# Serial deadlines for the first loads, heavier transposes in the scheduler's model, and an exponential table kept per head pair

**Profiler page.** One profiled execution on the slowest core, in us unless ns is written; L12 is line 12 of the kernel. 1 busy time (PEld: TensorE's weight loads), 2 busy tenths in 40 slices (PEclk: granted clock), 3 DMA queues, 4 the chain that ended last, 5 costly groups with the idle time before them and its releaser, 6 DMA issues.

```text
span 1298.1 us, 27186 instructions; the slowest of 8 cores (1295.1 to 1298.1 us)
## 1 busy us (share of the span) xinstructions
PE 1255.1 (97%) x8145; PEld 596.3 (46%) x8308; DVE 964.7 (74%) x1763; ACT 742.5 (57%) x1090; POOL 508.8 (39%) x768
## 2 busy tenths in 40 slices
PE   5989999999999999999999999999999999999996
PEld 3434444444444444444444444444444444444443
DVE  2479976878777686776867768787776867868487
ACT  5775565655536565565654546565564555656562
POOL 2455442533334342443533424434344323424242
PEclk9999999999999999999999999999999999999999
DMA  9993323312233322323213223123232223232022
GB/s 292 324 252 107 88 72 86 90 42 74 72 84 90 82 67 57 83 75 89 74 42 89 75 83 90 47 69 79 78 90 75 73 58 86 74 86 58 10 74 74
DMA packets 125712, 117.15 MB, mean 90 GB/s; under 512 B 103168, under 2 KB 103168, under 8 KB 125440
## 3 DMA queue, kind: packets, MB, share of 16 engines
q1 hardware_dynamic: 125568, 115.40, 32.3%
HBM read 57.69 MB, written 33.55 MB: 70 GB/s over the span
## 4 chain that ended last, share of the span: by engine, by line
PE 92%; DMA 3%; issue 2%; DVE 2%; ACT 1%; SPq 1%; POOL 0%; DVEq 0%; ACTq 0%; POOLq 0%
PE mm L673 32%; PE sc L673 16%; PE mm L684 13%; PE mm L787 12%; PE sc L1015 6%; PE sc L959 5%; PE sc L787 4%; PE sc L684 4%; DMA xs<-w_in 3%; PE sc L856 1%; DVE xs L617 0%; SPq L587 0%; ACT PT L972 0%; DVE xs L926 0%; DVE tz L744 0%
## 5 line engine op out<-in xcount | busy, mean ns | idle before, releaser
L673 PE MATMUL mm<-xnT,w_in_sb 128*128 128x512 bf16 x2002 | 491.9, 379 | 9.3 <-POOL w_in_sb L511 3.8
L972 ACT ACTIVATE PT<-sc 128x1024 bf16<-128x1024 f32 (+1 forms) x288 | 269.9, 1001 | 122.7 <-PE sc L959 121.9
L673 PEld LDWEIGHTS mm<-xnT,w_in_sb 128*128 128x128 bf16 x2072 | 195.3, 98 | 204.8 <-issue 20.1
L673 PE MATMUL sc<-xnT,w_in_sb 128*128 128x512 bf16 x971 | 242.3, 379 | 1.9 <-DVE tz L744 0.6
L1015 PE MATMUL sc<-vA,PT 128*128 128x65 bf16 x2240 | 203.2, 193 | 5.3 <-DVE PT L999 1.8
L1015 PEld LDWEIGHTS sc<-vA,PT 128*128 128x128 bf16 x2240 | 149.3, 97 | 109.3 <-issue 3.5
L1033 POOL TENSOR_TENSOR pvs<-pvs,rden 128x256 f32<-128x256 f32 x128 | 124.6, 974 | 154.6 <-DVE rden L1032 91.3
L999 DVE TENSOR_TENSOR PT<-PT,etab 128x512 bf16<-128x512 bf16 (+1 forms) x304 | 119.9, 404 | 87.4 <-ACT PT L972 83.3
L684 PE MATMUL mm<-w_in_sb,xnT 128*128 128x512 bf16 x745 | 180.5, 379 | 1.2 <-issue 0.6
L787 PE MATMUL mm<-w_out_sb,yT 128*128 128x512 bf16 x695 | 170.4, 379 | 1.3 <-DVE xs L793 0.3
L673 PEld LDWEIGHTS sc<-xnT,w_in_sb 128*128 128x128 bf16 x1000 | 94.0, 98 | 102.5 <-issue 7.8
(11 more groups left out here) (111 smaller groups left out, 1474.1 us busy)
## 6 DMA issues: line engine op xcount, KB each, us to landing
xs<-x SPq DMA_DIRECT2D x64, 512.0 KB, 5.0
out<-xs SPq DMA_DIRECT2D x62, 512.0 KB, 3.3
xs<-w_in SPq DMA_DIRECT2D x20, 512.0 KB, 12.7
g1bc_sb<-w_in SPq DMA_DIRECT2D x4, 512.0 KB, 13.1
b1bc_sb<-w_in SPq DMA_DIRECT2D x4, 512.0 KB, 14.7
vA<-w_in SPq DMA_DIRECT2D x4, 512.0 KB, 13.8
yT<-ytok SPq DMA_TRANSPOSE x128, 2.3
xnT<-rtab SPq DMA_DIRECT2D x1, 1024.0 KB, 15.2
```

The lines of the kernel that those rows point to most:

```text
L673: P.op("pe", lambda e, i=i, kc=kc: e.matmul(mm[i][:, :], lhsT=w_in_sb[:, kc, c0:c0 + 128], rhs=xnT[:, sl, kc, :], start=(kc == 0), stop=(k ...
L972: P.op("act", lambda e, x=x, sp=sp, w=w: e.activation(out=PT[:, sp, :, 0:w], in_=sc[x][:, :, 0:w], func=AF.Exp, scale=0.125), reads=scr[x] ...
```

**Starting point.**

| what | before |
|---|---|
| time, median of 3 runs | 1300.98 us (1300.01 to 1301.29) |
| the profiled execution's own time | 1299.6 us |
| span of its slowest core | 1298.1 us |
| TensorE matmul busy | 1255.1 us (97%) |
| VectorE, ScalarE, GpSimd busy | 964.7, 742.5, 508.8 us |
| DMA busy share, 0 to 80 us | 0.85 to 1.18 |
| DMA busy share, 100 to 1270 us | 0.24 to 0.29 |
| TensorE busy in the first 20 us | 7.38 us |
| TensorE busy from 70 to 80 us | 6.18 us |
| TensorE busy from 1270 us to the end | 17.81 us of 28 |

**Reference program.**

```python
x = layer_norm(x, ln0_g, ln0_b)
proj = x @ w_in                       # q, k, v, z_a, B, C, h, z_c, 512 columns each
y_att = chunk_attention(q, k, v, rel_bias) * silu(z_a)   # 64-frame chunks, 8 chunks back
y_conv = B * conv3(C * h) * silu(z_c)
h = concat(y_att, y_conv) @ w_out
x = layer_norm(ALPHA * x + h, ln_g, ln_b)
```

**Patch.** Four things. First, the loads of the first block's tiles, of the constants, of the weights and of the second block's tiles are marked as a chain: going backwards through the recorded nodes, each one's latest start is at most the next one's less the next one's time on the stream. Second, a DMA transpose adds 7.6 us per MB to the stream of the scheduler's model, where it added 1.2/0.31 = 3.9. Third, the exponential table, one resource so far, becomes one per head, and the clearing of its corner is done per pair; the multiply by the table waits for its pair's heads only. Fourth, two small things: the last output multiply no longer names the scratch buffer of the squares among its reads, and the set of "slow" units keeps the generators themselves and not only their ids, which another generator can get again once the first is gone.

```diff
+TR_MB = 7.6
+CHAIN = True
...
+        link = 1e9
         for k in range(len(nodes) - 1, -1, -1):
             n = nodes[k]
             if not succ[k]:
                 n["alap"] = min(n["alap"], n["at"] + 60.0, t + 8.0)
             n["alap"] -= n.get("early", 0.0)
+            if n.get("chain"):
+                n["alap"] = min(n["alap"], link)
+                link = n["alap"] - n["mb"] / DMA_MB
...
-                dmaq = max(dmaq, s + 0.15) - n["mb"] * 1.2 / DMA_MB
+                dmaq = max(dmaq, s + 0.15) - n["mb"] * TR_MB
...
         P.dma("sp", lambda e: e.dma_start(out=xs[:, s, :], in_=x_d[n]), "xl%d" % s, writes=["xs%d" % s])
+        if b == 0:
+            P.nodes[-1]["chain"] = CHAIN
...
     P.dma("sp", lambda e: e.dma_start(out=cst[:], in_=cst_d), "cst", writes=["cst"], mb=0.02)
+    P.nodes[-1]["chain"] = CHAIN
...
-                reads=xn1 + ["nrc"], writes=["etab"], us=t_act(256, 1))
-        P.op("pool", lambda e: e.memset(etab[64:128, :, 0:64], 0.0), writes=["etab"], us=0.5)
+                reads=xn1 + ["nrc"], writes=["etab%d" % h], us=t_act(256, 1))
+            if h % 2:
+                P.op("pool", lambda e, h=h: e.memset(etab[64:128, h - 1:h + 1, 0:64], 0.0),
+                     writes=["etab%d" % (h - 1), "etab%d" % h], us=0.2)
...
         P.dma("sp", lambda e: e.dma_start(out=buf, in_=src), "ws_" + br[0], writes=br)
+        P.nodes[-1]["chain"] = CHAIN
...
                         load_tile(1, t)
+                        P.nodes[-1]["chain"] = CHAIN
...
-                reads=yr + ["rstd1_%d" % t, "b1bc", "xs%d" % s, "xhb%d" % (t % 2)], writes=[nm], us=1.28 / wide_ + 0.05 * wide_)
+                reads=yr + ["rstd1_%d" % t, "b1bc", "xs%d" % s], writes=[nm], us=1.28 / wide_ + 0.05 * wide_)
...
-            reads=rs + ["etab"], writes=rs, us=t_dve(2 * n, 2.0) + 0.06)
+            reads=rs + ["etab%d" % (2 * pair), "etab%d" % (2 * pair + 1)], writes=rs, us=t_dve(2 * n, 2.0) + 0.06)
...
-    slow = set()
+    slow = {}
 
     def gated(g):
-        slow.add(id(g))
+        slow[id(g)] = g
         return g
```

**Estimate beforehand.** TensorE, busy for 97% of the span, was taken to set the time, leaving gains only in the first 80 us and behind the last matmul: 2 + 0.3 us, from 1301.0 to 1298.6 us, range 1295 to 1303.

**Effect.** The kernel needs nearly the same time, 0.29% more.

The changed kernel takes 1303.78 us (median) beside 1300.71 us for the kernel before, measured together; the ratio is 1.0029, with a 95% interval from 1.002 to 1.0038. It is slower. In some executions (2 of the 11 of the changed kernel) the cores of one die show a lower granted clock (0.81 to 0.84 where the others have 0.996) and take up to 250 us longer; the ratios and the medians under the experiments leave such executions out, and without them the two medians here are 1303.70 and 1300.36 us. The profiled execution took 1303.66 us, with a span of 1302.1 us on its slowest core (before: 1299.6 and 1298.1 us).

The account below looks back on a forecast made before the run.

Parts of the forecast that it names:

- In the middle, placements of the attention batches may shift, at an expected price of nothing.: Middle of the kernel: attention batches may be placed elsewhere, expected to cost nothing.
- The strongest way to the other side: Transposes pushed behind weights arrive late for the next block's first projections, plus a few small stands per block: 1304 us.
- About 2 us back of the 3.8: Start: loading one w_in block ahead of the transposes wins back about 2 us of TensorE's 3.8 us stand.
- The 0.2 us for the second block's transposes: Start: TensorE stands only 0.2 us for the second block's transposed activations, read as their slack, so they are nearly due.
- The load was not put ahead of the transposes: Start: the scheduler should put the w_in load, which SyncE reached after issuing two transposes, ahead of those transposes.
- The exponential table by pairs: Concerns early multiplies only; given nothing beyond that.
- About 0.3 us: Tail: the dropped read frees about 2 us of the square's wait; VectorE is full, so the end gains about 0.3 us.
- the 2 us for which the square had waited: Tail: ScalarE's square waited for the output multiply that read its scratch buffer; dropping the read frees about 2 us.

**Why the prediction was wrong.**

The prediction was 1298.6 us, faster (2 and 0.3 us off 1301.0 give 1298.7); the kernel takes 1303.78 us beside 1300.71 us, slower, and outside the predicted range of 1295 to 1303. In the median of six cores the start won 1.3 us, the middle lost 4.3 and the tail 0.6.

**Main cause.** In the middle TensorE stood 3.5 us for DMA transposes of the next block's activations, in blocks 3 to 15 (of 16, counted from 0), where the kernel before stood 0. Two things met. First, the chain of deadlines and the heavier transposes turned the scheduler's order: the last two transposes of a block are now issued 1.4 us apart in all of these 13 blocks, where ten had them 3.35 apart, and the last one 3.5 us ahead of its first reader instead of 4.0. What it may land late without TensorE standing fell from 0.6 to 0.1 us. Second, in some blocks a fetch of instructions lies over that transpose, which then lands after 3.8 to 4.8 us (medians of the cores in blocks 4, 12, 13 and 14) instead of 3.1 to 3.3, and TensorE stands for the difference. Of the 3.5 us, 1.9 lie in blocks whose pair the change brought together. The other 1.7, 1.55 of them in block 13, lie in two blocks that were bunched before as well; in block 13 a fetch now falls on the last transpose where none did before.

With both the chain and the heavier transposes undone, the stands fell to 0.16 us, and the fetches too went back to about their old places. With the transposes merely issued some 2 us earlier the stands were 0 in the median of the cores, though fetches still stretched some transposes to 5 us and more. With TensorE's fetches moved by 96 instructions, and nothing else, two of the stands went, that of block 13 among them, and two new ones came elsewhere. So the thin slack and the fetches are shown to make the stands together. No run keeps the old order with the new places of the fetches; how much block 13 would have stood there is not shown (its slack was 0.1 us in the old order too).

**"In the middle, placements of the attention batches may shift, at an expected price of nothing."** This step failed, and it decided the sign. It rested on the middle having no waits to speak of before, which shows that nothing was to be won there, not that nothing was to be lost. The list of waits does not show a slack of 0.6 us. And it was not the attention batches that moved; the scheduler counts the cost of a transpose in every block, so the heavier transposes reach all of them. Even the chain, which marks only loads of the start, turns the order of all later blocks when it is put in alone; how is not shown.

**The strongest way to the other side.** It was named as late transposes for the next block's first projections plus a few small stands per block, 1304 us. That is near to what happened, in size and in place, partly by luck. The reason given was another: transposes pushed behind the weights, which is a matter of the start. There the stand for the second block's transposed activations became smaller (1.7 to 2.1 us on three of six cores before, 0.7 us on three now); the transposes of the later blocks made the loss. With the chain put in alone the named way did come: all six cores stood 0.6 to 2.5 us for the second block's activations, and that kernel took 1310.84 us.

**"About 2 us back of the 3.8" in the start.** The place was right and the size a little off: the start as a whole gained 1.3 us in the median of the cores. But 3.8 us was the stand of one core for a late block of weights; over the six cores with complete records it was 0 to 4.5 us, and it is 2.5 to 3.0 us now. The 0.2 us for the second block's transposes, taken for their slack, was one core's too; on three others it was 1.7 to 2.1 us. The load was not put ahead of the transposes, as the prediction had it; it still left 5.6 us after the first issue of a pair (4.9 before on the same core). Which of the two marks on the scheduler earns the gain is open: in profiles of one execution each, the heavier transposes alone gave a start 0.9 us shorter than the kernel before, the chain alone 2.5 us longer, and neither of them 1.3 us longer, where nothing was expected. The last three ran beside a kernel before that itself took 1.4 us more than with the result, so they are uncertain by about that much. The exponential table by pairs was given nothing, and no run takes it alone.

**"About 0.3 us" in the tail from the dropped read.** Wrong in sign, though the step that was argued nearly held. VectorE is full there, as the prediction read it, so the 2 us for which the square had waited were not worth 2 us; by its new order the last store is issued 0.15 us earlier after the last matmul (7.91 us, before 8.06). What the sum left out is the landing of the stores: freed from the read, the squares run earlier, all output multiplies go behind the other work, and the stores leave bunched, the last four 0.66 us behind a larger one instead of 3.05. The last one lands 2.7 to 3.1 us after its issue instead of 2.1 to 2.4, and the tail grew from 10.55 to 11.18 us. With the read put back into the changed kernel the last store was issued 1.1 us earlier and landed in 2.1 to 2.4 us again; the tail took 9.35 us. So the dropped read costs this kernel 1.8 us.

**What to carry to other kernels.**

Where a list scheduler orders the whole program, a mark meant for the first microseconds can turn the order of all later blocks; compare the later blocks first, by the start of the n-th matmul, before looking at the place that was edited. Look at all cores: the stand on which a step of this prediction rested was 3.8 us on one core and 0 on another. Ahead of a transfer that TensorE will read, a list of waits that is empty says nothing of the slack: take issue, landing and first reader of each block, and issue the transfer ahead of its reader by its worst landing (here 6.3 us) rather than by its median (3.1 us). A dependence that looks superfluous may be what keeps an order good; drop it only with what it ordered in view, the landing of the last stores included.

**What the runs showed of the hardware that was not expected.**

Fetches of instructions go through the same DMA engines as the data and can stretch a DMA transpose that they lie over: the last two transposes of a block took 3.0 to 3.4 us from issue to landing in all runs where no fetch lay over them, and up to 6.3 us where one did. They are few, 70 packets on one queue and 74 on another, together 0.6% of the DMA engines' time in the page of the kernel before. A single 16 KB packet over the last transpose was enough for 4.66 us of landing and a stand of 1.39 us.

Not every such fetch delays: of the last two transposes of blocks 3 to 15 in the changed kernel, 72 on the eight cores had a packet over some part of their way from issue to landing, and 31 of these landed within 3.4 us. One difference that the runs show is the distance of the pair. In the kernel before a 16 KB packet began 0.1 to 0.2 us behind the issue of block 15's last transpose on every core, and it landed in 3.1 to 3.4 us, with the other transpose of the pair 3.35 us ahead. In the changed kernel one began there at block 12 on four cores, with the other transpose 1.37 us ahead, and it landed in 3.8 to 4.0 us. Why is not shown.

The Trainium skill, page "Runtime: NRT & Kernel Launch", section "Instruction fetch mechanics", says that each sequencer refills its instructions in blocks of 16 KiB by a DMA queue of its own, and that the cost is mostly hidden. The trace agrees with the block for one queue (16 KB packets, moved by adding instructions to TensorE's stream alone) and shows 8 KB packets on the other; it shows these two queues of fetches for a core, not one for each engine. The cost that these runs show came up on a transfer of another queue.
